# Second chunk of x loaded ahead of the modulation weights, these taken in quarters

## The diff under test

Chunk 1 of x and the first weight block are loaded ahead of `w_ada`, whose columns are regrouped on the host into four quarters: quarter `q` holds the 256 shift and 256 scale columns of two tiles `k`, as eight transfers of 256 KB. VectorE sums each quarter over `k` in the PSUM bank `po` (of the first quarter only the 256 scale columns; TensorE makes the shift row itself), the last step writes the sum to `k_t`, and the columns of a quarter are taken after three sums of the next one. The statistics and normalization of chunks 0 and 1 come before nearly all of the sums (chunk 0 is normalized by VectorE and ScalarE in halves, chunk 1 by ScalarE alone). The tiles are taken in the order `tile_at`: after each quarter two tiles of chunk 0 and two of chunk 1, 16 in all, then chunks 2 and 3 as before. For the first 14 ScalarE makes both the modulated tile and `h_hi`, and GpSimd all `h_lo`. The logits of chunk 1 are computed after its key products, behind the first three transposes of chunk 2. The lambda sums move behind the tiles of chunk 2. Cut to its core:

```diff
@@ -45,6 +45,8 @@
 COLUMNS = 4 * KT + B_HEADS + 1
+PIECES = 4
+PK = KT // PIECES
@@ -180,7 +182,7 @@
             early_hi = early.enter_context(nc.sbuf_tensor("early_hi", [P, KT, SEQ], F32))
-            w_ada_sb = early.enter_context(nc.sbuf_tensor("w_ada_sb", [P, 2, KT, 2, CH], F32))
+            w_ada_sb = early.enter_context(nc.sbuf_tensor("w_ada_sb", [P, PIECES, KT, CH], F32))
         with ExitStack() as late:
@@ -365,12 +367,19 @@
         def norm_on_dve(ch, j):
-            return j < (TPC // 2 if ch < 2 else 1)
+            return j < (TPC // 2, 0, TPC // 2, 1)[ch]
...
-        shift_row, scale_sum, both_sum = k_t[0:1, 0:CH], k_t[:, CH:2 * CH], k_t[:, 2 * CH:4 * CH]
+        def piece_sum(q):
+            return k_t[:, q * CH:(q + 1) * CH]
+        shift_row = k_t[0:1, 0:PK * P]
+        tile_at = [(ch, k) for q in range(PIECES) for ch in range(2) for k in range(q * PK, (q + 1) * PK)]
+        tile_at += [(ch, k) for ch in range(2, NC) for k in range(KT)]
+        IN_PIECE, PAIRED = 2 * PK, 2 * KT
@@ -410,13 +419,11 @@
-            ch, k = divmod(t, KT)
-            return ch == 0 and k < KT // 2
+            return False
...
-            ch, k = divmod(t, KT)
-            return ch > 0
+            return t >= PAIRED - 2
@@ -507,17 +514,17 @@
-            def load_ada(half):
+            def load_ada(q):
                 for k in range(KT):
-                    sp.dma_start(w_ada_sb[:, half, k], w_ada[half, k]).then_inc(ada_in[half * KT + k], 16)
+                    sp.dma_start(w_ada_sb[:, q, k], w_ada[q, k]).then_inc(ada_in[q * KT + k], 16)
+            load_x(1)
+            load_block(0)
             load_ada(0)
-            load_block(0)
             sp.dma_start(early_sb[:, :], early_cols).then_inc(early_in, 16)
-            load_ada(1)
-            load_x(1)
+            for q in range(1, PIECES):
+                load_ada(q)
             load_x(2)
             sp.dma_start(sel_sb[:, :, :], selectors.rearrange("b (a n) -> b a n", a=NEAR // SEL)).then_inc(sel_in, 16)
@@ -602,19 +609,19 @@
             def split_h(t):
-                ch, k = divmod(t, KT)
+                ch, k = tile_at[t]
                 pool.wait_ge(*h_top(t))
...
+            pool.wait_ge(norm_ready, 2)
+            split_lo(0)
             pool.wait_ge(early_in, 16)
...
             pool.tensor_tensor(bf_w[:, :, LO_AT:BF_COLS], bf_raw, bf_w[:, :, 0:B_HEADS].bitcast(F32), ALU.subtract).then_inc(bf_ready, 1)
-            split_lo(0)
             for t in range(NC * KT):
@@ -766,31 +773,36 @@
             normalize(0, range(TPC))
+            inverse_deviation(1)
+            split_hi(0)
+            normalize(1, range(TPC - 1))
             act.wait_ge(ada_rows, 1)
-            act.activation(shift_row, misc[0][0:1, :], ACT.Copy).then_inc(ada_copied, 1)
-            split_hi(0)
-            act.wait_ge(mod_ready, 2)
-            for t in range(NC * KT):
-                ch, k = divmod(t, KT)
-                if t == KT // 2:
-                    act.wait_ge(lam_ready, 2)
-                    act.activation(lam_sum[:, :], lam_sum[:, :], ACT.Exp).then_inc(lam_ready, 1)
-                    act.wait_ge(mod_ready, 4)
+            act.activation(shift_row, misc[0][0:1, 0:PK * P], ACT.Copy).then_inc(ada_copied, 1)
+            normalize(1, range(TPC - 1, TPC))
+            for t in range(PAIRED):
+                if t % IN_PIECE == 0:
+                    act.wait_ge(mod_ready, 2 * (t // IN_PIECE + 1))
                 modulate(t)
...
                     top(t)
-                if ch == 0 and k == KT - 2:
-                    inverse_deviation(1)
-                if ch == 0 and k == KT - 1:
-                    normalize(1, range(TPC))
-                if ch and k == 2:
+            inverse_deviation(2)
+            normalize(2, range(TPC))
+            take_k(0, 0)
+            take_z(0)
+            for t in range(PAIRED, NC * KT):
+                ch, k = tile_at[t]
+                modulate(t)
+                if k == 2:
                     if ch + 1 < NC:
...
                     take_z(ch - 1)
-                if ch and ch + 1 < NC and 3 <= k < 2 + TPC:
+                if ch + 1 < NC and 3 <= k < 2 + TPC:
                     normalize(ch + 1, range(k - 2, k - 1))
-                if ch == NC - 2 and k == KT - 1:
+                if ch + 1 < NC and k == KT - 2:
+                    act.wait_ge(lam_ready, 2)
+                    act.activation(lam_sum[:, :], lam_sum[:, :], ACT.Exp).then_inc(lam_ready, 1)
+                if ch + 1 < NC and k == KT - 1:
                     split_hi(1)
@@ -963,26 +975,28 @@
-            def sum_scale(n):
-                half, k = divmod(n, KT)
+            def sum_piece(n):
+                q, k = divmod(n, KT)
                 dve.wait_ge(ada_in[n], 16)
-                total = both_sum if half else scale_sum
-                src = w_ada_sb[:, 1, k].rearrange("p s n -> p (s n)") if half else w_ada_sb[:, 0, k, 1, :]
-                if k:
+                cols = slice(0 if q else PK * P, CH)
+                src, running = w_ada_sb[:, q, k, cols], po[:, cols]
+                if n:
                     dve.wait_ge(ada_acc, n)
-                    ins = dve.scalar_tensor_tensor(total, src, silu_c[:, k:k + 1], total, ALU.mult, ALU.add)
+                if k == 0:
+                    ins = dve.tensor_scalar(running, src, silu_c[:, k:k + 1], None, ALU.mult)
                 else:
-                    ins = dve.tensor_scalar(total, src, silu_c[:, k:k + 1], None, ALU.mult)
+                    total = piece_sum(q)[:, cols] if k == KT - 1 else running
+                    ins = dve.scalar_tensor_tensor(total, src, silu_c[:, k:k + 1], running, ALU.mult, ALU.add)
                 ins.then_inc(ada_acc, 1)
-            def modulation(half):
-                dve.wait_ge(ada_cols, half + 1)
-                at = slice(half * KT // 2, (half + 1) * KT // 2)
-                low, high = (slice(s * KT + half * KT // 2, s * KT + (half + 1) * KT // 2) for s in range(2))
-                dve.tensor_tensor(shift[:, at], po[:, low], ada_bias[:, low], ALU.add).then_inc(mod_ready, 1)
-                dve.scalar_tensor_tensor(scale1[:, at], po[:, high], 1.0, ada_bias[:, high], ALU.add, ALU.add).then_inc(mod_ready, 1)
+            def modulation(q):
+                dve.wait_ge(ada_cols, q + 1)
+                at = slice(q * PK, (q + 1) * PK)
+                low, high = (misc[1][:, (2 * q + i) * PK:(2 * q + i + 1) * PK] for i in range(2))
+                dve.tensor_tensor(shift[:, at], low, ada_bias[:, q * PK:(q + 1) * PK], ALU.add).then_inc(mod_ready, 1)
+                dve.scalar_tensor_tensor(scale1[:, at], high, 1.0, ada_bias[:, KT + q * PK:KT + (q + 1) * PK], ALU.add, ALU.add).then_inc(mod_ready, 1)
@@ -991,31 +1005,31 @@
-            for n in range(2 * TPC):
-                half_stats(0, n)
-            statistics(0)
-            deviation(0)
-            normalize(0)
-            for n in range(KT):
-                sum_scale(n)
-            modulation(0)
-            for k in range(KT // 2):
-                sum_scale(KT + 2 * k)
-                sum_scale(KT + 2 * k + 1)
-                split_h(k)
-                if k == 0:
-                    lambda_products()
-            lambdas()
-            half_stats(1, 0)
-            half_stats(1, 1)
-            modulation(1)
+            for ch in range(2):
+                for n in range(2 * TPC):
+                    half_stats(ch, n)
+                statistics(ch)
+                if ch:
+                    for n in range(2):
+                        sum_piece(n)
+                deviation(ch)
+                normalize(ch)
+            for n in range(2, PIECES * KT):
+                sum_piece(n)
+                if n >= KT and n % KT == 2:
+                    modulation(n // KT - 1)
+            for n in range(2):
+                half_stats(2, n)
+            modulation(PIECES - 1)
             for n in range(2, 2 * TPC):
-                half_stats(1, n)
-            statistics(1)
-            deviation(1)
-            normalize(1)
+                half_stats(2, n)
+            for t in range(PAIRED - 2, PAIRED):
+                split_h(t)
+            statistics(2)
+            deviation(2)
+            normalize(2)
             for n in range(TPC):
-                half_stats(2, n)
+                half_stats(3, n)
@@ -1037,24 +1051,27 @@
-            for ch in range(1, NC):
-                for k in range(KT):
-                    split_h(ch * KT + k)
-                    if ch + 1 < NC:
-                        if k < 2:
-                            half_stats(ch + 1, TPC + 2 * k)
-                            half_stats(ch + 1, TPC + 2 * k + 1)
-                        if k == 1:
-                            statistics(ch + 1)
-                        if k == 2:
-                            deviation(ch + 1)
-                            normalize(ch + 1)
-                    if ch + 2 < NC and k >= 4:
-                        half_stats(ch + 2, k - 4)
```

(179 more changed lines are left out.)

## The computation

```python
ada = jax.nn.silu(c) @ w_ada[layer] + b_ada[layer]              # 1024 -> 3 x 1024
shift, scale, gate = jnp.split(ada, 3, axis=-1)
h = _layernorm(x) * (1.0 + scale[:, None]) + shift[:, None]      # x is 2048 x 1024
proj = h @ w_in[layer]                                           # 1024 -> 7176 columns
aq, ak, av, ag, bq, bk, bv, bg, bf = jnp.split(proj, offsets, axis=-1)
...
log_f = jax.nn.log_sigmoid(bf.astype(jnp.float32) + b_forget[layer].astype(jnp.float32))
...
y = jnp.concatenate([ya * jax.nn.silu(ag), yb * jax.nn.silu(bg)], axis=-1) @ w_out[layer]
x = _layernorm_affine(DEEPNORM_ALPHA * x + gate[:, None] * y, ln_g[layer], ln_b[layer])
```

## Baseline

| | |
|---|---|
| profiled execution | 654.41 us, span of the slowest core 652.6 us |
| spans of the eight cores | 649.7 to 652.6 us, granted clock 0.975 to 0.980 |
| TensorE products (PE) | 609.8 us busy, 93% |
| VectorE (DVE) | 410.2 us, 63% |
| ScalarE (ACT) | 250.1 us, 38% |
| GpSimd (POOL) | 186.9 us, 29% |

### Its profile

How to read it: one execution, slowest core, us unless ns; L and a number is a source line. 1 busy time by engine, 2 the same in 40 slices (tenths; PEclk the granted TensorE clock), 3 DMA queues, 4 the chain that set the end, 5 groups by cost and what they waited for, 6 DMA issues and landing times.

```text
span 652.6 us, 9188 instructions; the slowest of 8 cores (649.7 to 652.6 us)
## 1 busy us (share of the span) xinstructions
PE 609.8 (93%) x3232; PEld 489.0 (75%) x3232; DVE 410.2 (63%) x958; ACT 250.1 (38%) x577; POOL 186.9 (29%) x202
## 2 busy tenths in 40 slices
PE   0766999999999999999999999999999999999994
PEld 0244677888868887888788878887888788878883
DVE  4588965567566865688568855824561456145777
ACT  1335674442144314431343135504450445048600
POOL 0104675053013501260027001800180018005900
PEclk9985999999999999999999999999999999999898
DMA  7999001001010302030203020202020102005801
GB/s 231 338 319 287 6 2 64 2 33 49 22 60 17 98 16 81 18 97 17 81 17 98 17 65 2 65 1 65 2 66 1 64 2 66 1 32 156 265 1 64
DMA packets 20558, 47.07 MB, mean 72 GB/s; under 512 B 2080, under 2 KB 6432, under 8 KB 20512
## 3 DMA queue, kind: packets, MB, share of 16 engines
q1 hardware_dynamic: 20512, 46.48, 22.5%
HBM read 45.42 MB, written 1.05 MB: 71 GB/s over the span
## 4 chain that ended last, share of the span: by engine, by line
PE 83%; DVE 6%; DMA 3%; POOL 2%; issue 2%; ACT 2%; SPq 1%; DVEq 0%; POOLq 0%; ACTq 0%
PE proj L1425 19%; PE proj L1427 19%; PE proj L1426 19%; PE st L1495 9%; DMA w_ada_sb<-in_w_ada 3%; PE po L1539 3%; PE po L1533 3%; PE misc L1518 2%; POOL acc_den L640 2%; DVE k_t L974 1%; PE po L1511 1%; PE st L1355 1%; DVE h_hi L932 1%; DVE stats L900 1%; PE proj L1615 1%
## 5 line engine op out<-in xcount | busy, mean ns | idle before, releaser
L1425 PE MATMUL proj<-h_hi,w_hi 128*128 128x512 f32 (+1 forms) x608 | 265.6, 437 | 0.0
L1426 PE MATMUL proj<-h_lo,w_hi 128*128 128x512 f32 (+1 forms) x608 | 225.0, 370 | 0.0
L1427 PE MATMUL proj<-h_hi,w_lo 128*128 128x512 f32 (+1 forms) x608 | 225.0, 370 | 0.0
L1425 PEld LDWEIGHTS proj<-h_hi,w_hi 128*128 128x128 f32 x608 | 115.0, 189 | 22.2 <-issue 8.5
L1426 PEld LDWEIGHTS proj<-h_lo,w_hi 128*128 128x128 f32 x608 | 115.2, 189 | 21.0 <-issue 7.4
L1427 PEld LDWEIGHTS proj<-h_hi,w_lo 128*128 128x128 f32 x608 | 114.6, 188 | 20.4
L602 POOL TENSOR_TENSOR w_lo<-w_raw,w_hi 128x512 fp32r<-128x512 f32 x32 | 40.5, 1287 | 251.3 <-ACT w_hi L679 251.3
L640 POOL TENSOR_TENSOR acc_den<-scores,acc_den 128x448 f32<-128x448 f32 (+6 forms) x104 | 82.7, 795 | 15.2 <-POOL acc_den L640 0.4
L1495 PE MATMUL st<-q_pad,k_t 128*128 128x512 f32 (+15 forms) x256 | 81.3, 399 | 2.0 <-ACT scores L741 1.4
L703 ACT ACTIVATE k_t<-proj 128x512 f32<-128x512 f32 x32 | 19.1, 596 | 140.9 <-PE proj L1427 137.6
L945 DVE TENSOR_TENSOR w_lo<-w_raw,w_hi 128x512 fp32r<-128x512 f32 x32 | 27.1, 888 | 52.6 <-ACT w_hi L679 52.5
(11 more groups left out here) (201 smaller groups left out, 778.5 us busy)
## 6 DMA issues: line engine op xcount, KB each, us to landing
w_raw<-in_w_blocks SPq DMA_DIRECT2D x32, 512.0 KB, 4.0
w_ada_sb<-in_w_ada SPq DMA_DIRECT2D x16, 512.0 KB, 16.9
early_hi<-in_x SPq DMA_DIRECT2D x8, 512.0 KB, 13.0
y_t<-in_w_gate SPq DMA_DIRECT2D x16, 256.0 KB, 2.9
late_lo<-in_x SPq DMA_DIRECT2D x4, 512.0 KB, 11.7
late_hi<-in_w_out SPq DMA_DIRECT2D x4, 512.0 KB, 7.8
late_lo<-in_w_out SPq DMA_DIRECT2D x4, 512.0 KB, 6.5
y_t<-in_x SPq DMA_DIRECT2D x2, 512.0 KB, 18.9
```

Of the source, the lines that this page charges most:

```text
L1425: pe.matmul(out_ap, w_hi[:, hi_slot(b), k, :], hi, start=(k == 0), stop=False)
L1426: pe.matmul(out_ap, w_hi[:, hi_slot(b), k, :], lo, start=False, stop=False)
L1427: ins = pe.matmul(out_ap, w_lo[:, b % 3, k, :], hi, start=False, stop=(k == KT - 1))
```

## Measured

Change in run time: -1.1%.

The changed kernel takes 648.06 us (median of 4) against 655.1 us before; the ratio is 0.9894, with a 95% interval of 0.9872 to 0.9917. That is 7 us less, where 12.5 were forecast. One of its four executions, 722.14 us, ran four cores at a granted clock of 0.83 to 0.87 and counts in no ratio; the median of the other three is 647.98.

What follows compares the result with a forecast made beforehand. Only the start up to the first scores changes, paced by VectorE's sums; behind it TensorE is 90% busy. Queries move from 109.9 to about 96 us, about 14 us less, minus 1.5 for logits: 642.5 us, range 638 to 648.5.

Steps and rivals of the forecast that it cites:

- Time saved at the start stays saved: Behind the first scores: TensorE is busy at 90% or more, so time saved at the start should stay saved.
- The sums cost 0.75 to 0.8 us each, also through PSUM: VectorE's modulation sums: 24 sums of 512 columns at 0.75 us, after the first quarter taking 0.8 us each.
- The way to the other side: Sums through PSUM cost 1.2 us and TensorE runs at half clock: 16 us or more added, 658 us; slower 0.03.
- The quarters are paced by VectorE's sums, 6.8 us each, and the last modulation comes near 50 us: Start of kernel: ScalarE's 6.2 us per quarter fits within VectorE's 6.8; sums end near 48, last modulation near 50 us.
- TensorE sits at half clock through the paired tiles: Paired tiles at the start: half of the slower case, which adds 16 us or more with dearer sums; slower 0.03.
- From the last modulation it is some 46 us to the queries: Last modulation near 50 us, chunk 2's first tile rounded near 62, then 33.6 us as before to queries at about 96.
- 1.5 us back for the deferred logits of chunk 1: Wait before chunk 2: some 4 us of TensorE logits fall partly into it; 1.5 us left for those that don't fit.

## Afterwards

### Why the forecast had the direction right and nearly twice the size

**Outright: the kernel became 7 us faster (648.06 against 655.1 us), mainly because eight more tiles are done before the last piece of the modulation, 12 instead of 4 of the 32.** In the kernel before, ScalarE had to wait 11.2 us at a stretch for the second half of the modulation:

```profile
47.87 0.78 ACT L687 ACTIVATE acc_max<-st,shift,scale 128x512 f32<-128x512 f32 x1 [11.21 <-DVE scale L985]
```

Before, 28 tiles of 32 were left when the last modulation was taken, and the first queries were read 61.9 us later (medians over the cores); now 20 are left, and it is 45.7 us. The last modulation itself comes 10.0 us later, at 56.7 instead of 46.7 us. 16.2 less 10.0 is 6.2 us at the queries; the last 0.8 us arises behind them and was not traced. With chunk 1 of x, its statistics and its normalization moved ahead and nothing else, the last modulation came 7.2 us later and the queries 5.8 us sooner after it, and the kernel took 656.09 us: a loss of 1.7 us by the ratio. That accounts for 7.2 of the 10.0 us and for 5.8 of the 16.2; the other 10.4 us, by difference, go with the eight tiles.

With the tiles left unpaired and the rest of the change kept, the kernel takes 652.3 us, against 645.1 with pairs, both with the columns early in TensorE's order. So pairing is the larger part of the gain: 4.2 us lie between the unpaired kernel and the changed one, which even takes its columns later. The rest of the change is worth 2.4 us together; what the quarters alone, the other split of the work or the later logits give, no run separates.

One more thing differs between the two kernels: before, TensorE ran at half clock from 50 to 60 us on the slowest core, and now it runs at full clock from 42 to 65 us on all eight. The chain of before holds this much of TensorE between 48 and 63 us:

```profile
57.62 1.10 PE st L1355 x4
```

By that chain the half clock cost before at most 1.1 us there; no run tests it.

**Time saved at the start stays saved: right.** 6.2 us at the queries became 7.0 at the end.

**The sums cost 0.75 to 0.8 us each, also through PSUM: right but for the spacing.** A sum of 512 columns takes 0.76 us in PSUM against 0.75 in SBUF, but one starts every 0.85 us, where the forecast had 0.8. Over the 24 sums that is 1.2 us. The way to the other side, sums of 1.2 us, did not come about.

**The quarters are paced by VectorE's sums, 6.8 us each, and the last modulation comes near 50 us: this step failed.** They are paced by a circle that the forecast didn't follow. The columns of a quarter (small products that add its sums over the partitions) run on TensorE and take 1.0 us. Then come the modulation, ScalarE's first tile (1.5 us), GpSimd's lower half (1.3), and three tiles' products of 1.6, 1.6 and 0.8 us before TensorE comes to the next columns, though their sums had been ready for 2.8 us. From the second modulation on that is 8.1 us, on every core; the period before it took 8.0 to 9.5 us. The last modulation came at 56.7. The forecast compared the busy time per quarter of two engines (ScalarE 6.2, VectorE 6.8 us) and took the larger; TensorE was not in the comparison. It is the busiest, but not for 8.1 us either: 7.7 us of the second period (from the second to the third modulation) and 6.7 of the third, on the slowest core. ScalarE took 5.5 us instead of 6.2, as its instructions last 0.78 us but start every 0.66.

With the columns moved up by one to two tiles in TensorE's order the third period fell to 6.3 us, the last modulation to 52.7 and the time to 645.1 us: 4.0 of the 6.7 us. TensorE then has no gap left in its last two periods on the slowest core, so its own work sets the pace, and still not VectorE's sums. Asking for the modulation three sums later instead left the period at 8.1 and cost 2.6 us. TensorE's products can't make way for the columns: the Trainium skill, PSUM — Partial Sum Buffer, section Engine vs sequencer instructions, has it that matmuls start and complete in program order. By that rule a ready column waits for whatever stands before it, and the trace agrees: ready at 44.8, started at 47.65 us.

**"TensorE sits at half clock through the paired tiles" was named only as part of the way to a slower kernel; it happened for part of them.** The granted clock is 0.50 between 34 and 38 us on five of the eight cores, after a stretch in which TensorE had nearly nothing to do (no product from 30 to 32 us on the slowest), and the first two tiles take 5.5 us of TensorE on the slowest core, where two tiles of the next quarter take 3.0. In the changed kernel the time from the first to the second modulation was 9.4 to 9.5 us on the two cores where it was longest and 8.0 to 8.1 on the two where it was shortest, which were back at 2.4 GHz by 38 us. From this the clock is worth up to some 1.4 us there, an estimate. With the columns moved up, a core at 2.4 GHz went through the second period in 7.3 us, one that began it at 1.2 GHz in 9.1. Where added products that nobody reads (fillers) kept the clock up as well, on two cores, the last modulation came at 51.1 us, within 1.1 us of the forecast. How much time this costs the kernel as a whole stays open: the fillers cost as much as they gave (644.45 against 645.1 us).

**From the last modulation it is some 46 us to the queries: right.** The forecast had them at 50 and 96 us; measured were 45.7 us, and 46.4 with the columns moved up. Within it, chunk 2's first tile came 12.4 us after the modulation on the slowest core (12 forecast), and the queries 34.7 us behind that (33.6).

The term that was mis-sized is thus the last modulation: 6.7 us late, against which the sum held 1.5 us back for the deferred logits of chunk 1. Of the 6.7 us, 4.0 came back when the columns moved up and another 1.6 on the two cores that kept the full clock with the fillers; the 1.1 us left were not traced.

### What to carry to other kernels

When work is cut into pieces that pass through several engines, a piece's period can be a closed circle of hand-overs that is longer than any engine's busy time, here 8.1 us: write the circle down, with what stands in front of each step in its engine's order, and put every engine into the comparison, TensorE too. When the circle was cut here, TensorE had no gap left and set the pace. A small product on which the next piece depends belongs right where its input becomes ready, ahead of bulk products; here moving three groups of columns was worth 2.5 to 3 us. And overlapping pays for the tiles it takes off the end (7.2 us for six tiles), while moving a load and its work ahead by themselves only moved the same microseconds from behind a milestone to ahead of it.

### What the runs showed of the hardware

A multiplication of 512 columns by a scalar per partition took 0.49 us from SBUF to SBUF before (the first sum of the first half), and 0.75 us with its result in PSUM after, while the sums with two inputs took 0.75 and 0.76 us. On all eight cores the first is 0.49 and the second 0.75 to 0.76 us. The two lines, first before, then after:

```profile
17.48 0.49 DVE L976 TENSOR_SCALAR k_t<-w_ada_sb,silu_c 128x512 f32<-128x512 f32 x1
```

```profile
28.43 0.75 DVE L987 TENSOR_SCALAR po<-w_ada_sb,silu_c 128x512 f32<-128x512 f32 x1 [1.01 <-DMA w_ada_sb<-in_w_ada]
```

The Trainium skill, VectorE: DVE Perf Modes, section Why PSUM operands drop a tier, says that an operand in PSUM holds float32 to the lowest rate; these two lines agree. Only the first sum of each quarter pays for it.

The clock also differs between cores that run the same program in the same execution: with the columns moved up, 1.00 on core 3 and 0.50 on core 6 from 38 to 42 us.
